# Moving gate passes, forget scan and mask preparation within the projections and the gated attention

**Profile.** The page is one execution under the profiler, slowest core; times in us unless marked ns, Lnnn a source line. Parts: engine busy times, 40 slices in busy tenths (PEclk is TensorE's granted clock), DMA queues, the critical chain, the costliest instruction groups (busy, mean ns, idle before and its releaser), DMA issues. The chain is left out here.

```text
span 1194.7 us, 17651 instructions
## 1 busy us (share of the span) xinstructions
PE 1068.0 (89%) x6043; PEld 859.3 (72%) x6043; DVE 818.7 (69%) x1035; ACT 541.9 (45%) x657; POOL 286.7 (24%) x212
## 2 busy tenths in 40 slices
PE   5999999969589777888869999489999999999996
PEld 4879999959565544555538887468888888888884
DVE  6713999958773574555635444779898898888883
ACT  4316422213223342333433110278787787787772
POOL 4011343110501000000000000023554644644631
PEclk9999999989876598988989999589999999999998
DMA  6301121111202356555366112499989999866643
GB/s 223 65 1 36 36 53 36 39 33 38 71 16 60 101 166 180 159 156 158 98 200 244 71 71 89 173 336 403 386 316 321 388 406 388 283 228 176 191 109 51
DMA packets 96814, 195.84 MB, mean 164 GB/s; under 512 B 18539, under 2 KB 72144, under 8 KB 84444
## 3 DMA queue, kind: packets, MB, share of 16 engines
q1 hardware_dynamic: 88684, 165.96, 39.7%
q0 software_dynamic: 7776, 27.99, 9.1%
q10 hardware_dynamic: 288, 1.05, 0.2%
HBM read 209.12 MB, written 23.89 MB: 195 GB/s over the span
## 5 line engine op out<-in xcount | busy, mean ns | idle before, releaser
L2300 PE MATMUL ps<-low,hgT_hi 128*128 128x512 f32 x352 | 139.3, 396 | 0.0
L185 PE MATMUL ps<-hT_hi,wz_hi 128*128 128x352 f32 x384 | 127.3, 331 | 0.0
L185 PE MATMUL ps<-hT_lo,wz_hi 128*128 128x352 f32 x384 | 124.1, 323 | 0.0
L185 PE MATMUL ps<-hT_hi,wz_lo 128*128 128x352 f32 x384 | 124.1, 323 | 0.0
L552 DVE SCALAR_TENSOR_TENSOR Z<-Z,tapT 128x512 f32<-128x512 f32 (+29 forms) x79 | 106.8, 1392 | 3.3 <-issue 0.4
L2211 DVE TENSOR_TENSOR low<-wg,wg_hi 128x2048 fp32r<-128x2048 f32 x44 | 100.6, 2287 | 10.2 <-PE ps L2301 9.2
L2090 POOL DMA_INDIRECT out_y_rows<-yo,scol x22 | 54.8, 2492 | 192.4 <-ACT yo L2158 166.3
L2221 DVE TENSOR_TENSOR low<-wu,wu_hi 128x2048 fp32r<-128x2048 f32 x44 | 98.8, 2285 | 1.5 <-ACT wu_hi L2130 1.5
L2231 DVE TENSOR_TENSOR low<-wd,wd_hi 128x2048 fp32r<-128x2048 f32 x42 | 95.6, 2288 | 1.2 <-ACT wd_hi L2136 1.2
L1659 POOL DMA_DIRECT2D normed_rows<-h x9 | 4.9, 542 | 360.4 <-DVE h L1722 360.4
L2123 ACT CAST wg_hi<-wg 128x2048 fp32r<-128x2048 f32 x44 | 82.3, 1907 | 14.0 <-DMA wg<-in_exp_w_gate 13.5
(11 more groups left out here) (456 smaller groups left out, 2490.4 us busy)
## 6 DMA issues: line engine op xcount, KB each, us to landing
wg<-in_exp_w_gate SPq DMA_DIRECT2D x44, 1024.0 KB
wu<-in_exp_w_up SPq DMA_DIRECT2D x44, 1024.0 KB
wd<-in_exp_w_down SPq DMA_DIRECT2D x44, 1024.0 KB
kpg<-in_cache_k SPq DMA_DIRECT2D x128, 128.0 KB, 2.0
vpg<-in_cache_v SPq DMA_DIRECT2D x128, 128.0 KB, 2.5
wz<-in_w_in SPq DMA_DIRECT2D x16, 512.0 KB, 4.1
out_y_rows<-x SPq DMA_DIRECT2D x9, 512.0 KB, 2.6
x<-in_x_prompt SPq DMA_DIRECT2D x8, 512.0 KB, 11.5
```

The source lines that it names most:

```text
L185: i = e.matmul(out, a, b, start=(k == n == 0), stop=(k == len(pairs) - 1 and n == 2))
L2300: e.matmul(ps[:, 2 * b + n, :], rows_hi[:, k, :], low(b, c)[:, k - c * KC // 2, :], start=False, stop=False)
```

**Timings so far.**

| | before |
|---|---|
| median of 3 runs | 1201.12 us (1198.86 to 1205.97) |
| profiled execution, its own time | 1196.66 us |
| its span | 1194.7 us |
| TensorE (PE) busy | 1068.0 us, 89% |
| VectorE (DVE) busy | 818.7 us, 69% |
| ScalarE (ACT) busy | 541.9 us, 45% |
| GpSimd (POOL) busy | 286.7 us, 24% |

**Reference program.**

```python
log_alpha = jax.nn.log_sigmoid((g_a @ p['gla_w_a2'] + p['gla_b_a']).astype(F32)) / GLA_TAU
o_gla, gla_state = gla_run(gla_s0, gheads(g_q), gheads(g_k), gheads(g_v), gheads(log_alpha))
...
log_f = jax.nn.log_sigmoid((f_f + p['fox_b_f']).astype(F32))
o_fox = fox_run(fq, fk, fv, log_f, fox_past).reshape(bsz, seq_len, GROUP_WIDTH)
u = c_a * jax.nn.sigmoid(c_b)
u_ext = jnp.concatenate([conv_prefix.astype(u.dtype), u], axis=1)
o_conv = jax.nn.silu(layer_norm(causal_dwconv(u_ext, p['conv_w'], p['conv_b']), p['conv_ln_g'], p['conv_ln_b']))
o_pool, pool_state = pool_mix(p_u, pool_prefix, start, p['pool_w'], p['pool_scale'])
mix = jnp.concatenate([o_gla, o_fox, o_conv.astype(x.dtype), o_pool], axis=-1)
```

**Modification.** It has two parts. In the projections, the matmuls of the gates stand together after the small projection instead of after the first and second product of a tile, and ScalarE's three gate passes follow each other. The forget gates' passes move to a later product, and VectorE's forget scan moves from between the taps to behind the convolution. In the gated attention, VectorE copies the decays, masks the first scores and computes the states first; the sample masks and scaled sample states are made between tiles (after the third and fourth tile index), the pooling counts after the last tile, and TensorE multiplies the sample masks at tile index 5 instead of 0. No computation is added or removed. GpSimd's pool sums keep their place.

```diff
--- before.py
+++ after.py
@@ -276,8 +276,9 @@
 
         SIG_AT = (filled(ZCB), filled(ZCB + 1))
         TAIL_AT, MEAN_AT, VAR_AT, NORM_AT = SIG_AT[1] + 7, 40, 42, 42
-        LA_AT, DECAY_AT = NCH + 1, SIG_AT[1] - 2
+        LA_AT, DECAY_AT = NCH, SIG_AT[1] - 2
         Q_AT = of_group(ZFQ)
+        FORGET_AT = of_group(ZQ)
         fox_norms = [(z, n) for z in (ZFK, ZFK + 1) for n in range(NCH)]
         NN = len(fox_norms)
         PU_AT = filled(ZPU)
@@ -438,18 +439,19 @@
                             e.activation(m.Z[:, z, cols(n % NCH)], here, ACT.Copy, scale=HD ** -0.5).then_inc(z_out, 1)
                         else:
                             e.copy(m.Z[:, z, cols(n % NCH)], here).then_inc(z_out, 1)
-                    if n == LA_AT:
+                    if n == LA_AT - 1:
                         e.wait_ge(la_x, 6)
                         e.activation(tmp, la, ACT.Abs)
+                        e.drain()
+                        e.activation(tmp, tmp, ACT.Exp, scale=-1.0)
+                        e.drain()
+                        e.activation(tmp, tmp, ACT.Ln, bias=1.0).then_inc(la_t, 1)
+                    if n == FORGET_AT:
                         e.wait_ge(f_x, 1)
                         e.activation(ft[F4, :], fx[F4, :], ACT.Abs)
                         e.drain()
-                    if n == LA_AT + 1:
-                        e.activation(tmp, tmp, ACT.Exp, scale=-1.0)
                         e.activation(ft[F4, :], ft[F4, :], ACT.Exp, scale=-1.0)
                         e.drain()
-                    if n == LA_AT + 2:
-                        e.activation(tmp, tmp, ACT.Ln, bias=1.0).then_inc(la_t, 1)
                         e.activation(ft[F4, :], ft[F4, :], ACT.Ln, bias=1.0).then_inc(f_t, 1)
                     if n == DECAY_AT - 1:
                         e.wait_ge(la_s, 1)
@@ -581,10 +583,6 @@
                 gated(0)
                 for k in range(TAPS - 1, TAPS - 1 - ALONE, -1):
                     tap_alone(k, 0)
-                e.wait_ge(f_t, 1)
-                e.scalar_tensor_tensor(out=fx[F4, :], in0=fx[F4, :], scalar=0.0, in1=ft[F4, :], op0=ALU.min, op1=ALU.subtract)
-                e.drain()
-                e.tensor_tensor_scan(m.CF[F4, 0:SEQ], m.ones[F4, 0:1].broadcast_to([H, SEQ]), fx[F4, 0:SEQ], 0.0, ALU.mult, ALU.add)
                 gated(1)
                 for k in range(TAPS - 1 - ALONE, -1, -1):
                     tap(k, 0)
@@ -602,6 +600,10 @@
                     e.drain()
                     i = e.tensor_scalar(y[:, c, SEQ:TOK], y[:, c, SEQ:TOK], m.cb[:, c:c + 1], None, ALU.add)
                 i.then_inc(y_done, 1)
+                e.wait_ge(f_t, 1)
+                e.scalar_tensor_tensor(out=fx[F4, :], in0=fx[F4, :], scalar=0.0, in1=ft[F4, :], op0=ALU.min, op1=ALU.subtract)
+                e.drain()
+                e.tensor_tensor_scan(m.CF[F4, 0:SEQ], m.ones[F4, 0:1].broadcast_to([H, SEQ]), fx[F4, 0:SEQ], 0.0, ALU.mult, ALU.add)
                 e.wait_ge(q_root, 1)
                 rows = (NT - 1) * H
                 e.reciprocal(m.lft[:, 0:NT - 1, H:2 * H], qstd[:, 0:rows].rearrange("p (t h) -> p t h", h=H))
@@ -701,10 +703,7 @@
                     if n == LA_AT:
                         e.wait_ge(z_out, NCH)
                         e.wait_ge(v_out, NT)
-                        for i in range(4):
-                            decays(i)
-                    if n == LA_AT + 1:
-                        for i in range(4, 2 * NCH):
+                        for i in range(2 * NCH):
                             decays(i)
                     if 0 <= n - Q_AT - 2 < 6:
                         row_sums(n - Q_AT - 2)
@@ -907,23 +906,10 @@
                 e.tensor_copy(m.lft[:, 0:NT - 1, 0:H], ps[:, 7, 0:H * NT].rearrange("p (t c) -> p t c", c=H)[:, 0:NT - 1, :])
                 e.tensor_copy(m.lft[0:NS, NT - 1, 0:H], ps[0:NS, 7, H * (NT - 1):H * NT]).then_inc(f_out, 1)
 
-                for b in range(DEC_B):
-                    i = e.tensor_scalar(vmask[:, b, :], m.V[0:NS, NT - 1, 0:W], m.sampmask[:, DEC_L * b + DEC_L - 1:DEC_L * b + DEC_L], None, ALU.mult)
-                i.then_inc(vm_ready, 1)
-                for g, w in enumerate(WINDOWS):
-                    o, c = HD * (g % 2), g // 2
-                    e.tensor_scalar(rcount[o:o + HD, c, :], m.count[o:o + HD, :], float(w), None, ALU.min)
-                e.drain()
-                e.reciprocal(rcount[:], rcount[:])
-                e.drain()
                 for c in range(2):
                     e.tensor_copy(keep[:, c], e_last[:, c, 0:NT - 1].unsqueeze(1).broadcast_to([P, HD, NT - 1]))
                 e.drain()
                 e.memset(keep[:, :, :, 0:1], 0.0)
-                e.wait_ge(st_in, 16 * (H + 1))
-                for c in range(2):
-                    i = e.tensor_tensor(SSsc[:, c], SS[:, c], e_mid[:, c, NT - 1:NC].unsqueeze(2).broadcast_to([P, DEC_B, HD]), ALU.mult)
-                i.then_inc(ss_sc, 1)
                 e.wait_ge(zeroed, 1)
 
                 def mask_scores(t):
@@ -959,6 +945,21 @@
                 e.tensor_copy(S[:], Sall[:, :, :, NT - 2]).then_inc(s_out, 1)
                 for t in range(2, NT):
                     mask_scores(t)
+                    if t == 3:
+                        for b in range(DEC_B):
+                            i = e.tensor_scalar(vmask[:, b, :], m.V[0:NS, NT - 1, 0:W], m.sampmask[:, DEC_L * b + DEC_L - 1:DEC_L * b + DEC_L], None, ALU.mult)
+                        i.then_inc(vm_ready, 1)
+                    if t == 4:
+                        e.wait_ge(st_in, 16 * (H + 1))
+                        for c in range(2):
+                            i = e.tensor_tensor(SSsc[:, c], SS[:, c], e_mid[:, c, NT - 1:NC].unsqueeze(2).broadcast_to([P, DEC_B, HD]), ALU.mult)
+                        i.then_inc(ss_sc, 1)
+                for g, w in enumerate(WINDOWS):
+                    o, c = HD * (g % 2), g // 2
+                    e.tensor_scalar(rcount[o:o + HD, c, :], m.count[o:o + HD, :], float(w), None, ALU.min)
+                e.drain()
+                e.reciprocal(rcount[:], rcount[:])
+                e.drain()
 
                 e.wait_ge(ss_mm, 1)
                 for c in range(2):
@@ -1046,7 +1047,6 @@
                                      start=True, stop=True, skip_group_check=True)
                     i.then_inc(kv_mm, 1)
                 e.wait_ge(ket_out, NT)
-                e.wait_ge(vm_ready, 1)
                 for t in range(NT):
                     r, b, last_t = rows_of(t), t % 2, t == NT - 1
                     if t == 1:
@@ -1072,8 +1072,9 @@
                         i = e.matmul(ps[o:o + HD, 4 + b, c * P:c * P + r], m.V[0:r, t, h * HD:h * HD + HD],
                                      at[0:r, b, h % 2, c, 0:r], start=(t == 0 and c == 0), stop=True, skip_group_check=True)
                     i.then_inc(o_mm, 1)
-                    if t == 0:
+                    if t == 5:
                         e.wait_ge(kv_read, 1)
+                        e.wait_ge(vm_ready, 1)
                         for h in range(H):
                             o, c = HD * (h % 2), h // 2
                             i = e.matmul(ps[o:o + HD, 6 + c, :].rearrange("p (b e) -> p b e", b=DEC_B), keT[0:NS, NT - 1, h * HD:h * HD + HD],
```

**Predicted.** The prediction took TensorE's two waits for VectorE (10.0 us in the projections, 14.3 us in the gated attention) as the bound where the change acts; savings of 6.7 and 7.5 us sum to 14 us, giving 1187 us, range 1179 to 1195.

**Outcome.** Change in run time: -0.77%.

The changed kernel takes 1192.96 us (median of 5 runs, 1192.45 to 1193.97), beside 1204.8 us for the kernel before in the same comparison (5 runs, 1198.86 to 1207.11). The ratio is 0.9923, with a 95% interval of 0.9897 to 0.9949: of some 1201 us that is 9.2 us less (6.1 to 12.4). So the two spans differ by only 4.1 us.

The account below looks back on a forecast made before the run.

Parts of the forecast that it names:

- Projections, forecast 6.7 us: Projections: of the 10.0 us TensorE waits for the convolution's end, an earlier gating and the moved forget scan save 6.7 us.
- the forget scan was to leave the chain: Projections: the scan (2.3 us) and the step before it (1.2 us) fit behind the convolution while TensorE forms the means.
- The first step: Projections: the logarithm comes some 11 us earlier, the sigmoid then sets the gating's start, giving about 3.2 us.
- Gated attention, forecast 7.5 us: Gated attention: masks, counts and scaled states leave the 14.3 us wait for the first masked scores; net gain 7.5 us.
- the states' chain: Gated attention: 5.3 us before, slower beside GpSimd's pool sums, holding the second tile until about 327 us, some 11 us earlier.
- The 4 us that were to come back between the tiles: Gated attention: about 4 us lost again to masks and scaled states between tiles and counts ahead of the sample states.
- The clock, left out of the sum: TensorE's granted clock: shorter waits may also spare some of its drop; no size was counted.
- all ahead of stages that TensorE leads: Behind both stages: TensorE leads what follows, so the whole 14 us gain was counted to the end, giving 1187 us.
- the sum of 14 us: Whole kernel: 6.7 us from the projections and 7.5 us from the gated attention, giving 1187 us.

**Why the prediction was right in direction and too large.**

**Main cause.** The kernel is faster because VectorE reaches two results earlier that TensorE waits for: the end of the convolution (wait 10.0 to 3.2 us) and the first masked scores and states of the gated attention (14.3 to 2.9 and 7.7 us). Each part alone gains: with the projections' part alone the kernel took 1197.41 us, with the attention's part alone 1198.78 us, where the kernel before took 1201.55 us beside them. The whole change takes 0.9923 (0.9897 to 0.9949) of the time before.

**Projections, forecast 6.7 us: right in size, in part by another path.** VectorE's gating, the product with a sigmoid ahead of the convolution, was to start at the first sigmoid instead of behind the gates' chain (3.2 us) and the forget scan was to leave the chain (3.5 us). From the small projection's copy to the gated attention the five traces with this part have 213.9 to 215.8 us, the three without it 220.1 to 222.1 us: 6.6 us between the means. The first step is as forecast: the gating began at 120.08 instead of 122.85 us, and its idle time there ends with the sigmoid. But this gating then took 2.98 instead of 1.26 us, and with the scan gone VectorE waited 3.67 us for the second sigmoid, in all five traces, a wait that the sum did not have. Against the small projection's copy the convolution ended 5.0 us earlier in the changed kernel's trace (158.2 instead of 163.2 us), not 6.7 us; TensorE came to its wait 1.7 us later, and the way from the convolution's end to the gated attention was 1.1 us shorter, for reasons that were not followed. That the sum of 6.7 us came out is thus partly luck.

**Gated attention, forecast 7.5 us: right in mechanism, a little too large.** From its first transpose to the first matmul of FoX, the attention with forget gates behind it, the stage took 61.5 to 62.6 us in four traces with the new order and 66.8 to 68.1 us in three with the old one: 5.8 us between the means. The mis-sized term is the states' chain. The prediction let the second tile of tokens begin some 11 us earlier, with the states' chain at 5.3 us and somewhat more beside GpSimd's pool sums. The chain (product, scan, scaling) took 1.27, 3.81 and 3.30 us, 8.4 us together, and the tile began 8.9 us earlier against the stage's start (323.03 us less 300.86 us, 338.52 us less 307.45 us). The 4 us that were to come back between the tiles were too much: in this pair of traces the stage kept 6.6 us of the 8.9 us, so 2.3 us came back. With GpSimd's sums put off until the states were ready, the scan took 2.34 and the scaling 1.69 us, and the wait for the states fell from 7.7 to 4.6 us; so GpSimd beside VectorE is the reason. The masks then took 6.09 instead of 2.17 us, and the stage gained only half a microsecond. That pairing explains a second thing: the masks cost 7.11 us in the old place, beside the sums, and 2.17 us in the new, where they began at 327.07 us and GpSimd's last sum had ended at 325.5 us.

The Trainium skill, SBUF — State Buffer, section "Who interferes with whom", says that a VectorE instruction with two SBUF inputs contends with a GpSimd instruction that reads SBUF, and one with at most one SBUF input, outside certain modes, does not. The traces agree: the scan and the scaling (two SBUF inputs) slow from 2.34 and 1.69 us to 3.81 and 3.30 us, while the product that reads PSUM and SBUF takes 1.28 and 1.27 us. The masks and the copies of the decays (0.74 us without GpSimd beside them, 3.99 us with it) have one SBUF input and slow too; whether they run in those modes no run here shows.

**The clock, left out of the sum, worked inside the stage as hoped.** The prediction said that shorter waits may spare some of the clock's drop. In the stretch from some 7 us before the gated attention to FoX's first matmul TensorE spent 34 us at half clock before and 24 us after (summed over slices of 2.5 us), and the product of the sample masks shows it. What this gave the stage is contained in its 5.8 us and was not separated. In the kernel before (timeline of TensorE):

```profile
333.76 3.68 PE L1079 MATMUL ps<-vmask,keT 32*64 32x512 f32 x8 [0.63 <-DVE bsum L947]
```

In the changed kernel:

```profile
333.06 1.93 PE L1080 MATMUL ps<-vmask,keT 32*64 32x512 f32 x8
```

**The step that failed: "all ahead of stages that TensorE leads".** The prediction passed the sum of 14 us through to the end. By the means over the traces the two stages gave 12.4 us (13.2 us between the two traces of the kernel before and the changed one); 9.2 us came through in the time. Of the shortfall, 1.7 us are the gated attention's term, and some 3 us were lost behind the two stages. FoX, which follows, is not led by TensorE alone. Eight traces were compared: the kernel before, the changed one, each part of the change alone, the change with GpSimd's sums put off, the change with TensorE's waits in FoX filled with matmuls into an unused bank (at the stage's start, or in its first three samples), and the kernel before with the latter filling. In all eight the second sample's value product begins 78.0 to 79.7 us after FoX's first matmul, whatever the clock (means of 0.67 to 0.78 in that part). In four of them TensorE waits 4.1 to 5.1 us for pages of the cache just ahead of it; in the others what paces this part is not shown. When the filling at the stage's start brought the clock back earlier, TensorE reached the first value product sooner and waited 3.36 instead of 0.87 us for pages.

Behind that point FoX's length goes along with the place where the clock drops. With 1.00, 0.89 and 1.00 in the stretch 120 to 136 us after its start FoX took 219.6, 219.0 and 217.4 us; with 0.68 there it took 223.8 to 224.8 us in four traces. The steps inside the drop show it directly: from the 19th to the 21st of FoX's 32 row maxima it took 18.9 us in these four traces and 15.0 to 16.4 us in the four others. One of the four with 0.68 is the kernel before with the filling, without the change; in the eighth trace (GpSimd's sums put off, 225.2 us) the drop came earlier, between 79 and 120 us, with 0.72. A second loss stands where the experts begin: the first down product comes 39.0 to 39.5 us after the routing's gates are spread in five traces and 41.9 to 42.5 us in three, again with and without the change. In the three, ScalarE waited 2.7 to 3.8 us for the weights of an expert (1.4 to 2.0 us in the five), TensorE behind it 2.5 to 3.5 us (1.4 to 1.7 us), and then TensorE's clock was at 0.50 for a stretch, which it was not in the five. So between the traces of the kernel before and the changed one, 5 us of the lead were lost in FoX and 3.5 us at the experts' start, in the two places where executions differ with and without the change.

Traces that are alike in both places keep nearly what the two stages gave. Long in both are the changed kernel, without and with the filling (spans of 1190.6 and 1190.8 us), and the kernel before with the filling (1202.4 us): 11.6 to 11.8 us apart. Short in both are the kernel before (1194.7 us) and the two with one part of the change (1190.1 us for the projections, 1189.1 us for the gated attention): 4.6 and 5.6 us.

The Trainium skill, TensorE: Matmul & The Clock Gate, section "Part 1: The HAM clock gate", says that the number of matmuls at the low level, at a kernel's start, varies between executions of one kernel. The runs agree in kind: the kernel before had mean granted clocks from 0.923 to 0.932 in 19 runs.

**What stays open.** In the four traces with the whole change FoX was long each time (224.4 to 225.2 us), in the four others once (223.8 us). Whether the change makes the late drop likelier, or the executions fell so, these traces don't decide. Filling TensorE's earlier waits raised the clock before that stretch and did not prevent the drop; with both kernels filled, the traces kept 11.6 us of 11.9 us to the end, but the medians differed by 8.9 us (1193.03 and 1201.96 us). The five timed runs of the changed kernel lie within 1.5 us, beside its profiled execution, which was long in both places; those of the kernel before spread over 8 us, from above its profiled execution, which was short in both. So the missing 3 us or so may be a matter of which executions each median holds. The timed runs have no traces, and this is not shown.

**What to carry to other kernels.**

When two engines stand in one wait, order the slower one's work by what the waiting engine needs first, and price each moved instruction by who runs beside it in its new place: the masks fell from 7.11 to 2.17 us, the scan rose from 2.34 to 3.81 us. A lead of some microseconds is sure only up to the next stage that transfers or the clock pace; compare the same events along both traces, and more than one pair of executions, before counting it to the end. When work leaves a chain, ask what the chain waits for next: with the forget scan gone, VectorE waited 3.67 us for the second sigmoid.

**What was not expected of the hardware.**

Small copies on VectorE can be held up far beyond their size while GpSimd works: the copy of the last state (128x128) took 0.25 us before, 2.38 us in the changed kernel, beside GpSimd's sums, and 0.26 us with those sums put off.

A busy TensorE can stay at its low level. In the changed kernel it ran sixteen instructions with four partitions of input without a pause (timeline, then a stretch in it):

```profile
362.31 12.15 PE L1435 MATMUL ps<-CF,ident 4*128 4x512 f32 x16 [0.90 <-PEq L808]
```

```profile
365.00:374.00 9.00, 9.00 (x12) 3.20 (x10) 2.03 (x9) 2.92 (x5) 1.14 (x5) 0.50 0.48 142
```

The engine counts as busy for the whole stretch and the granted clock is 0.50, the 1.2 GHz level. It stays there until 395 us, past a wait of 5.2 us.
